# Weight-tile rounding and output order in the attention mixers of a split-precision encoder kernel

## What was changed

In the mixers the order in which ScalarE rounds weight tiles and that in which VectorE makes the remainders become two tables. Unit 7 is rounded by ScalarE ahead of the key copy of pair 1 instead of behind it; VectorE still takes it behind its key addition. Unit 15 goes behind the key copy and addition of pair 7, on both engines, and unit 16 from there to the next pair, ahead of unit 17. One output half of `w_o` tile 1 (row group 1, first half of the columns) moves from the filler of the last pair to the final group, so that five output halves instead of four stand between row group 0's last one and the transposes of its norm, and the filler of the last pair is reordered so that `w_o` tile 0 is used up by its third half (before, by its fifth). The amount of work is the same.

```diff
-        [("o", 0, 0, 1), ("o", 1, 0, 1), ("o", 0, 1, 0), ("o", 1, 1, 0), ("o", 0, 1, 1), ("o", 2, 0, 0)]]
+        [("o", 0, 0, 1), ("o", 0, 1, 0), ("o", 0, 1, 1), ("o", 1, 0, 1), ("o", 2, 0, 0)]]
 FILL_TURNED = [("o", 2, 0, 1)]
-LAST_OUT = [("o", 1, 1, 1), ("o", 2, 1, 0), ("o", 2, 1, 1), ("o", 3, 1, 0)]
+LAST_OUT = [("o", 1, 1, 0), ("o", 1, 1, 1), ("o", 2, 1, 0), ("o", 2, 1, 1), ("o", 3, 1, 0)]
...
-SPLIT_EARLY = [None, 8, None, None, 12, 13, 15, None]
-SPLIT_LATE = [7, 9, 10, 11, None, 14, 16, 17]
+HI_EARLY = [7, 8, None, None, 12, 13, None, 16]
+HI_LATE = [None, 9, 10, 11, None, 14, 15, 17]
+LO_EARLY = [None, 8, None, None, 12, 13, None, 16]
+LO_LATE = [7, 9, 10, 11, None, 14, 15, 17]
...
-                    if SPLIT_EARLY[pp]:
-                        hi_unit(n0 + SPLIT_EARLY[pp])
+                    if HI_EARLY[pp]:
+                        hi_unit(n0 + HI_EARLY[pp])
                     if pp + 1 < PAIRS:
                         qk_copy(m, pp + 1)
-                    if SPLIT_LATE[pp]:
-                        hi_unit(n0 + SPLIT_LATE[pp])
+                    if HI_LATE[pp]:
+                        hi_unit(n0 + HI_LATE[pp])
...
-                    if SPLIT_EARLY[pp]:
-                        lo_unit(n0 + SPLIT_EARLY[pp])
+                    if LO_EARLY[pp]:
+                        lo_unit(n0 + LO_EARLY[pp])
                     if pp + 1 < PAIRS:
                         qk_add(m, pp + 1)
-                        if SPLIT_LATE[pp]:
-                            lo_unit(n0 + SPLIT_LATE[pp])
+                        if LO_LATE[pp]:
+                            lo_unit(n0 + LO_LATE[pp])
                     if pp > 0:
                         headout_lo_part(m, pp - 1)
-                lo_unit(n0 + SPLIT_LATE[PAIRS - 1])
+                lo_unit(n0 + LO_LATE[PAIRS - 1])
```

## What the kernel has to compute

```python
def reference(x, ...):
    for i in range(DEPTH):                                   # DEPTH = 2
        h = swiglu(x, ffn_w_gate[i, 0], ffn_w_up[i, 0], ffn_w_down[i, 0])
        x = layer_norm(ALPHA * x + 0.5 * h, ln_g[i, 0], ln_b[i, 0])
        if i % N_MIXERS == 0:
            y = chunked_rel_attention(x, w_qkv_a[j], w_o_a[j], rel_bias)
        else:
            y = stick_breaking_attention(x, w_qkv_b[j], w_o_b[j])
        x = layer_norm(ALPHA * x + y, ln_g[i, 1], ln_b[i, 1])
        h = swiglu(x, ffn_w_gate[i, 1], ffn_w_up[i, 1], ffn_w_down[i, 1])
        x = layer_norm(ALPHA * x + 0.5 * h, ln_g[i, 2], ln_b[i, 2])
    return x
```

## Baseline

| | |
|---|---|
| median of 3 runs | 982.34 us (981.73 to 982.75) |
| the profiled execution | 982.12 us, span 980.4 us |
| TensorE busy | 967.9 us (99% of the span) |
| VectorE busy | 643.2 us (66%) |
| ScalarE busy | 487.4 us (50%) |
| one `w_hi` rounding on ScalarE | 1.907 us (mean of 162) |
| one `w_lo` on VectorE | 2.291 us (mean of 162) |
| the first mixer in the trace | about 200 to 306 us |
| the second mixer in the trace | about 681 to 788 us |
| granted TensorE clock, mean | 0.998 |

### One profiled run, no edit

The page is one execution under the profiler, slowest core; times in us unless marked ns, Lnnn a source line. Parts: engine busy times, 40 slices in busy tenths (PEclk is TensorE's granted clock), DMA queues, the critical chain, the costliest instruction groups (busy, mean ns, idle before and its releaser), DMA issues.

```text
span 980.4 us, 13660 instructions
## 1 busy us (share of the span) xinstructions
PE 967.9 (99%) x5190; PEld 812.8 (83%) x5190; DVE 643.2 (66%) x760; ACT 487.4 (50%) x603; POOL 41.9 (4%) x72
## 2 busy tenths in 40 slices
PE   8999999999999999999999999999999999999996
PEld 6888888887877888888888888888878788888885
DVE  5666774676667766664676666638777676667635
ACT  5555562356663555563345555433656445555530
POOL 1100000010101000000000000001111100000000
PEclk9999999999999999999999999999999999999999
DMA  9956556576452665557555655754854546565611
GB/s 316 304 172 197 188 200 230 172 212 202 158 172 84 218 198 187 192 194 255 174 172 175 200 182 194 261 166 134 239 167 142 159 139 205 172 198 187 239 62 43
DMA packets 149243, 182.84 MB, mean 187 GB/s; under 512 B 5936, under 2 KB 128976, under 8 KB 149200
## 3 DMA queue, kind: packets, MB, share of 16 engines
q1 hardware_dynamic: 146320, 173.56, 54.5%
q0 software_dynamic: 2592, 8.17, 2.6%
q10 hardware_dynamic: 288, 0.52, 0.2%
HBM read 181.16 MB, written 1.07 MB: 186 GB/s over the span
## 4 chain that ended last, share of the span: by engine, by line
PE 93%; DVE 2%; issue 2%; ACT 2%; DMA 1%; POOL 0%; POOLq 0%; SPq 0%; DVEq 0%; ACTq 0%
PE psum L432 30%; PE psum L436 15%; PE psum L378 12%; PE psum L380 12%; PE psum L379 12%; PE psum L541 5%; PE psum L544 2%; PE psum L581 1%; PE psum L366 1%; PE psum L591 1%; ACT w_hi L678 1%; PE psum L603 1%; DMA raw<-in_ffn_w_up 1%; ACT probs L785 0%; DVE w_lo L874 0%
## 5 line engine op out<-in xcount | busy, mean ns | idle before, releaser
L874 DVE TENSOR_TENSOR w_lo<-raw,w_hi 128x2048 fp32r<-128x2048 f32 x162 | 369.2, 2291 | 193.7 <-ACT w_hi L678 193.4
L432 PE MATMUL psum<-xT,w_hi 128*128 128x512 f32 x1280 | 402.3, 396 | 0.0
L678 ACT ACTIVATE w_hi<-raw 128x2048 fp32r<-128x2048 f32 x162 | 307.3, 1907 | 98.7 <-PE psum L380 98.6
L436 PEld LDWEIGHTS psum<-xT,w_lo 128*128 128x128 f32 x1280 | 240.5, 188 | 56.8
L436 PE MATMUL psum<-xT,w_lo 128*128 128x256 f32 x1280 | 251.5, 278 | 0.0
L432 PEld LDWEIGHTS psum<-xT,w_hi 128*128 128x128 f32 x1280 | 195.2, 189 | 0.3
L378 PE MATMUL psum<-w_hi,hT_hi 128*128 128x512 f32 x416 | 163.3, 393 | 0.0
L379 PE MATMUL psum<-w_lo,hT_hi 128*128 128x512 f32 x416 | 162.0, 389 | 0.0
L380 PE MATMUL psum<-w_hi,hT_lo 128*128 128x512 f32 x416 | 162.0, 389 | 0.0
L722 ACT ACTIVATE hT_hi<-hiddenT 128x256 f32 (+1 forms) x80 | 33.4, 418 | 198.1 <-DVE hiddenT L903 198.1
L380 PEld LDWEIGHTS psum<-w_hi,hT_lo 128*128 128x128 f32 x416 | 78.1, 188 | 16.4
(11 more groups left out here) (79 smaller groups left out, 639.2 us busy)
## 6 DMA issues: line engine op xcount, KB each, us to landing
raw<-in_ffn_w_down SPq DMA_DIRECT2D x88, 512.0 KB, 4.1
raw<-in_ffn_w_gate SPq DMA_DIRECT2D x86, 512.0 KB, 4.0
raw<-in_ffn_w_up SPq DMA_DIRECT2D x86, 512.0 KB, 5.0
raw<-in_w_qkv_a SPq DMA_DIRECT2D x24, 512.0 KB, 5.4
raw<-in_w_qkv_b SPq DMA_DIRECT2D x24, 512.0 KB, 5.3
raw<-in_w_o_a SPq DMA_DIRECT2D x8, 512.0 KB, 4.3
raw<-in_w_o_b SPq DMA_DIRECT2D x8, 512.0 KB, 4.1
gain<-in_ln_g POOLq DMA_DIRECT2D x6, 512.0 KB, 3.8
```

The source lines that it names most:

```text
L432: pe.matmul(TILE[j][:, which, :], as_gu(w_hi[s])[:, k, at:at + P], xT[:, kk, :, :], start=kk == 0, stop=False)
L436: last = pe.matmul(TILE[j][:, which, 0:SEQ], as_gu(w_lo[s])[:, k, at:at + P], xT[:, kk, 0, :], start=False, stop=kk == KD - 1)
L678: act.activation(w_hi[slot][:], raw[raw_slot][:], ACT.Copy).then_inc(hi_done, 1)
L874: dve.tensor_tensor(w_lo[slot][:], raw[raw_slot][:], w_hi[slot][:], ALU.subtract).then_inc(lo_done, 1)
```

## Timing with the edit

The edit hardly moved the run time (-0.19%).

The changed kernel takes 980.40 us (median of 18 runs, 979.85 to 981.04) against 982.37 us for the kernel before (18 runs, 981.73 to 982.82): 1.97 us less, a ratio of 0.9981 (95% interval 0.9974 to 0.9988). The ratio says 0.19% less, the two medians alone 0.20%, so the result lies on the forecast's bound of 0.2% between "within" and "faster". The profiled execution has a span of 978.1 us against 980.4 us.

The account below looks back on a forecast made before the run. The prediction took TensorE, busy 99% of the span, to bound the kernel, so only its waits could go: 0.74 + 0.37 + 0.5 = 1.6 us, giving 980.7 us, range 979.8 to 982.0.

Parts of the forecast that it names:

- the forecast's bound of 0.2%: Whole kernel: chance of faster by over 0.2% (below 980.4 us) 0.34, within 0.2% 0.59, slower by over 0.2% 0.07.
- TensorE bounds the kernel, so only its waits can be given back: Mixers: TensorE waits three times for added keys, 1.6 us together, and twice for norm transposes, 0.8 us; only these can go.
- Unit 7 into ScalarE's idle time: Pair 1, both mixers: a 1.9 us rounding fits into 2.52 us idle; waits of 0.74 and 0.5 us go.
- Unit 15 behind the key addition of pair 7: First mixer, pair 7: with the 2.29 us remainder behind the key addition, the 0.37 us wait goes; second mixer has none.
- The fifth output half between row group 0's norm and its transposes brings nothing: Row group 0's transposes already started without a wait, so no gain; row group 1's two 0.4 us waits stay.
- The way it could end slower: Last pair: remainders of units 16 and 17 delay the last head output's low part, say 2 us per mixer, giving 984.7 us.
- The size of the sum, 1.6 us: Both mixers: the waits for added keys that go, 0.74 + 0.37 + 0.5 = 1.6 us, giving 980.7 us.

## Review

### Why the prediction was right, and where it was short

The forecast was 980.7 us with a range of 979.8 to 982.0 us; the kernel takes 980.40 us. The main cause is the length of VectorE's queue ahead of the key addition of pair 2 (heads are worked in pairs 0 to 7, and TensorE's scores of a pair wait for its added keys), in both mixers: with ScalarE's rounding of unit 7, the weight tile of that number, moved ahead of the key copy and nothing else changed, the kernel took 980.97 us against 982.44 us, 1.47 of the 1.97 us.

- **"TensorE bounds the kernel, so only its waits can be given back."** Right. TensorE is busy 99% of the span, before and after, and its instructions come 1.85 us earlier in three steps, each at a wait that has vanished.
- **Unit 7 into ScalarE's idle time.** Right. ScalarE was idle 2.52 us ahead of the key copy of pair 1; the rounding took 1.90 us of it and the copy still starts when TensorE has finished. VectorE no longer waits 1.11 us for the tile, so the weights of pair 1, the remainder of unit 8 and the key addition of pair 2 come 1.12 us earlier in the first mixer (232.93 to 231.43, less the 0.38 us that the profile was ahead by then) and 1.20 us in the second (714.78 to 711.94, less 1.64 us). TensorE's waits of 0.74 and 0.53 us were behind it, and the rest is now slack. For the second mixer this was read off the same 1.11 us on VectorE alone; there the chain also runs over a masking step on GpSimd that the forecast did not name. That the time came through that step whole was not worked out ahead, and so far it is luck (last section). A kernel that left unit 7 alone and put the remainder of unit 8 behind the key addition gave back the same (980.99 us), which shows that the queue is what counted.
- **Unit 15 behind the key addition of pair 7.** Right: the wait of 0.37 us went. With units 15 and 16 moved alone the kernel took 981.92 us against 982.44 us, a ratio of 0.9997 (0.9987 to 1.0006) that time alone doesn't prove; in the trace the stretch from pair 2 to pair 7 is 48.49 us against 48.94 us, and in the second mixer, which had no such wait, nothing changed.
- **The fifth output half between row group 0's norm and its transposes brings nothing.** Right. With the halves reordered alone the kernel took 982.37 us against 982.44 us (ratio 1.0, 0.9991 to 1.0009). Row group 0's norm ends 1.36 us earlier against TensorE's work, and its slack grew from 1.05 to 2.41 us. The transposes of row group 1 wait 0.38 us as ever, 6.91 us behind row group 0's first ones with and without the reordering. The forecast hung that norm on the last output half and on the last transposes of row group 0; in the trace's chain it is the transposes, over VectorE's copy of what they bring, and VectorE does not wait for the output half.
- **The way it could end slower**, the low part of the last head output pushed back by the remainders of units 16 and 17: it didn't happen. VectorE comes to that low part 0.36 us before ScalarE has made the high part (0.37 us before the change), so it still waits for ScalarE and not for a remainder. Unit 16's remainder went into time in which VectorE had been idle, 5.29 us at the end of the first mixer; with units 15 and 16 moved alone, 2.00 us of idle time were left behind it.
- **The size of the sum, 1.6 us.** A little short: the term mis-sized is what one wait is worth. The three waits were put down with their idle times, 0.74, 0.53 and 0.37 us, and gave 0.81, 0.59 and 0.45 us. A gap in TensorE's row runs from the modelled end of the matmul before to the start of the next one; without a wait the next one starts before that end. In the kernel after, the last matmul ahead of the scores of pair 2 is shown to end at 232.15 + 0.39 = 232.54 us, and the scores start at 232.48. What a wait costs is by how much the distance between the two starts grows: it was 233.67 - 232.53 = 1.14 us before and is 232.48 - 232.15 = 0.33 us after, 0.81 us less. This adds 0.21 us over the three waits, and 982.37 - 1.85 = 980.5 us is about 0.1 us above the time; that rest is below what the runs resolve. The rows, of the kernel before:

```profile
232.53 0.40 PE L604 MATMUL psum<-probsT,v 128*64 128x128 f32 x4
...
232.93 0.69 DVE L1047 TENSOR_TENSOR qkT<-psum,both 128x512 f32<-128x512 f32 x1
...
233.67 0.93 PE L581 MATMUL psum<-qkT 64*128 64x128 f32 x8 [0.74 <-DVE qkT L1047]
```

and of the kernel after:

```profile
232.15 0.39 PE L606 MATMUL psum<-probsT,v 128*64 128x128 f32 x4
232.48 0.93 PE L583 MATMUL psum<-qkT 64*128 64x128 f32 x8
```

The Trainium skill, Perfetto Trace Analysis, under "Tensor Engine Instruction (MATMUL, LD_WEIGHTS)", says that the end time of a matmul is worked out by the profiler from the instruction's size and not observed. The trace agrees as far as it goes, with an end shown 0.06 us past the next start; that matmuls truly overlap there would look the same, and no run here tells the two apart.

The chance of more than 0.2% was put at 0.34, and the result (0.19% by the ratio, 0.20% by the medians) is so near that bound that either side of it could have come out.

### What to carry to other kernels

When a saturated engine still shows short waits, follow each one back through the queue of the engine that releases it, and add up what stands in that queue ahead of the releasing instruction: work that nobody needs soon can go behind it, or the producer it waits for can move into idle time further ahead. Both worked here, for 1.45 and 1.47 us. Before work is moved to start a chain earlier, look whether the chain's consumer waits at all; here it did not, and the move bought only slack. And to weigh steps of half a microsecond, compare the distance between the starts of the same two instructions in both traces: these profiles differed by about 0.4 us from the first load alone.

### What the runs showed of the hardware that was not expected

GpSimd's masking step is held up by VectorE's remainders. A GpSimd select of `stick` (128x512) that overlaps no remainder takes 0.64 us; when it comes while VectorE makes a `w_lo`, it ends half a microsecond behind it, however early it began. Seven of the eight selects of `stick` overlap a remainder, in the kernel before and in the kernel after: they began 0.17 to 1.42 us before its end, took 0.67 to 1.92 us, and each ended 0.50 us after it. The kernel before, second mixer, VectorE and GpSimd; the last row is the select that overlaps none:

```profile
706.55 2.29 DVE L874 TENSOR_TENSOR w_lo<-raw,w_hi 128x2048 fp32r<-128x2048 f32 x1 [1.11 <-ACT w_hi L678]
...
707.42 1.92 POOL L1159 TENSOR_SCALAR_AFFINE_SELECT stick<-stick 128x512 f32<-128x512 f32 x1 [6.83 <-ACT stick L793]
...
747.09 0.64 POOL L1159 TENSOR_SCALAR_AFFINE_SELECT stick<-stick 128x512 f32<-128x512 f32 x1 [8.98 <-ACT stick L793]
```

The kernel after, at the same place as the first two:

```profile
703.72 2.28 DVE L876 TENSOR_TENSOR w_lo<-raw,w_hi 128x2048 fp32r<-128x2048 f32 x1
...
705.79 0.71 POOL L1161 TENSOR_SCALAR_AFFINE_SELECT stick<-stick 128x512 f32<-128x512 f32 x1 [6.84 <-ACT stick L795]
```

Before, the select ended at 709.34, 0.50 us after the remainder (708.84); after, at 706.50, again 0.50 us after it (706.00). In the kernel that makes unit 8's remainder behind the key addition of pair 2, the next select fell onto that remainder: it took 2.21 us where it had taken 0.71 us, and ended 0.50 us after it once more. Since the select was pinned to the end of the remainder, the 1.2 us by which unit 7's remainder came earlier went through GpSimd undiminished to the sticks and the second key addition. The Trainium skill, GPSIMD Engine Reference, under "Specifications", says that GpSimd shares its interfaces to SBUF with VectorE and that they contend when a VectorE instruction has two inputs in SBUF; the remainder has two (`raw` and `w_hi`), and by that rule the trace agrees (1.92 us against 0.64 us). No run here tried a remainder with one input in SBUF.
